# Staging buffers of their own for the first weights of a decoder layer, with a new order of casts, sines and transposes around them

### Which function is being tuned?

```python
h = rms_norm(x, g_norm[layer])                  # x (2048, 1024) on each core
proj = h @ w_in[layer]                          # w_in (1024, 7912)
(q_a, k_a, v_a, q_i, k_i, w_i, z_a, ...) = jnp.split(proj, split_at, axis=-1)
q_i = partial_rope(q_i.reshape(b, s, 8, 64), cos_a[:, :, None], sin_a[:, :, None])
k_i = partial_rope(k_i, cos_a, sin_a)
o_a = dsa_attention(q_a, k_a, v_a, q_i, k_i, w_i)   # picks 256 keys of each query by q_i, k_i, w_i
...                                             # two more mixers, the merge, the output projection
```

### What was edited?

Five staging buffers replace the two for "ki" and "qi" alone, so no load waits for a cast. On GpSimd the casts of "ki" and of the first two pieces of "qi" are placed ahead of the rotary tables, and the wait for the sines moves into the function that makes tables. The constants' part is given another range, which places the sines on ScalarE after the squares of the first three row tiles, and VectorE's last two steps of the angles after the first scaled row. In the queries the first half's transposes come at 0.3 of a round (0.4 before) and the second half's at 0.75 (0.7 before), with the evictions at the same numbers.

```diff
@@ pool_const
                 pool.wait_ge(const_ld[1].s, 16)
-                pool.wait_ge(trig_ready.s, 2)
@@ new
+        def first_weights_stage(st):
+            parts = [("ki", 0, 72)] + [("qi", s0, 128) for s0 in range(0, 512, 128)]
+            buf = ring(st, "first", [128, 8, 128], F32, 5)
+            def sp_first():
+                for m, (name, s0, n) in enumerate(parts):
+                    src, c0 = W[name][:2]
+                    sp.dma_start(out=buf[m][:, :, 0:n], in_=src[0:1024, c0 + s0:c0 + s0 + n].rearrange("(kc p) n -> p kc n", p=128)).then_inc(first_ld[m].s, 16)
+                    yield (m + 1) / 5
+            def pool_first():
+                for m, (name, s0, n) in enumerate(parts):
+                    pool.wait_ge(first_ld[m].s, 16)
+                    k = W[name][4]
+                    pool.tensor_tensor(out=wb[k][:, 0:8, s0:s0 + n], in0=buf[m][:, :, 0:n], in1=GK_NORM.unsqueeze(2).to_broadcast([128, 8, n]), op=ALU.mult).then_inc(first_done[k].s, 1)
+                    if m in (0, 4):
+                        pool.wait_ge(first_done[k].s, 1 if m == 0 else 4)
+                        pool.sem_inc(w_ready[k].s, 1)
+                    yield (m + 1) / 5
+            return {"sp": sp_first(), "pool": pool_first()}, lambda: None
@@ pool_tables
+            pool.wait_ge(trig_ready.s, 2)
@@ pe_queries
-                    yield (t + 0.4) / (N + 1)
+                    yield (t + 0.3) / (N + 1)
...
-                            yield (t + 0.7 + 0.3 * half) / (N + 1)
+                            yield (t + 0.75 + 0.25 * half) / (N + 1)
@@ act_queries
-                        yield (t + 0.4 + 0.3 * half) / (N + 1)
+                        yield (t + 0.3 + 0.45 * half) / (N + 1)
@@ the stage
-                run(part(const_stage(), -1.0, 0.02), part(rows_stage(pk), 0.0, 0.85), part(tables_stage([(CI, SI, 0, 8, None)]), 0.03, 0.04),
-                    part(load_stage(["ki", "qi"]), 0.05, 0.3), ...
+                run(part(const_stage(), -0.3, 0.13), part(rows_stage(pk), 0.0, 0.85), part(tables_stage([(CI, SI, 0, 8, None)]), 0.14, 0.15),
+                    part(first_weights_stage(pk), 0.05, 0.25), ...
```

More of the change, by code:

```diff
@@ L267, in load_stage @@
             return {"sp": sp_load(), "pool": pool_load()}, lambda: None
+        first_ld = [sig("first_ld%d" % k) for k in range(5)]
+        first_done = [sig("first_done0"), sig("first_done1")]
+        def first_weights_stage(st):
[16 more added lines that the diff above has]
+            return {"sp": sp_first(), "pool": pool_first()}, lambda: None
         def pe_weight(name):
@@ L937, in build_program @@
                 m1_t = sbt(pk, "rp_m1", [128, NT, 24], F32)
-                run(part(const_stage(), -1.0, 0.02), part(rows_stage(pk), 0.0, 0.85), part(tables_stage([(CI, SI, 0, 8, None)]), 0.03, 0.04),
-                    part(load_stage(["ki", "qi"]), 0.05, 0.3), part(index_keys_stage(pk, CI, SI, kiT, wall[:], wabs, wsgn, eyes, sgn_x, sgn_y), 0.23, 0.98),
+                run(part(const_stage(), -0.3, 0.13), part(rows_stage(pk), 0.0, 0.85), part(tables_stage([(CI, SI, 0, 8, None)]), 0.14, 0.15),
+                    part(first_weights_stage(pk), 0.05, 0.25), part(index_keys_stage(pk, CI, SI, kiT, wall[:], wabs, wsgn, eyes, sgn_x, sgn_y), 0.23, 0.98),
                     part(index_queries_stage(pk, CI, SI, wabs, qiT), 0.25, 1.0))
```

### Where does the old version spend its time?

The page is one execution under the profiler, slowest core; times in us unless marked ns, Lnnn a source line. Parts: engine busy times, 40 slices in busy tenths (PEclk is TensorE's granted clock), DMA queues, the critical chain, the costliest instruction groups (busy, mean ns, idle before and its releaser), DMA issues.

```text
span 1485.1 us, 23790 instructions; the slowest of 8 cores (1467.5 to 1485.1 us)
## 1 busy us (share of the span) xinstructions
PE 1167.0 (79%) x6760; PEld 489.1 (33%) x6829; DVE 835.8 (56%) x1375; ACT 941.6 (63%) x1442; POOL 383.5 (26%) x786
## 2 busy tenths in 40 slices
PE   1768886546289778889567779999885899999996
PEld 1442332112145222226334322222342344444432
DVE  4558889999766567765763352211234445555433
ACT  3437887999646689985467868999577332232300
POOL 2322233556536400003344450000004023223100
PEclk9888997766669799999788959999999999999999
DMA  7302101000210100003330040000004123333267
GB/s 216 111 2 58 44 16 30 1 1 22 54 40 10 38 1 1 1 1 61 85 86 1 1 114 1 1 0 1 1 1 128 29 64 79 85 92 93 79 192 240
DMA packets 118446, 77.38 MB, mean 52 GB/s; under 512 B 16560, under 2 KB 107824, under 8 KB 118320
## 3 DMA queue, kind: packets, MB, share of 16 engines
q1 hardware_dynamic: 113712, 67.47, 17.5%
q10 hardware_dynamic: 4608, 8.39, 1.5%
HBM read 67.42 MB, written 8.39 MB: 51 GB/s over the span
## 4 chain that ended last, share of the span: by engine, by line
PE 55%; ACT 13%; issue 13%; DVE 10%; DMA 4%; POOL 3%; ACTq 0%; DVEq 0%; POOLq 0%; SPq 0%
PE bank L279 33%; PE bank L874 7%; ACT sb_pT L819 5%; PE bank L889 5%; DMA sb_xres<-x 3%; PE bank L891 3%; DVE sb_scr L1094 2%; PE bank L1057 2%; PE bank L1043 2%; ACT sb_scr L1141 1%; DVE sb_bhss L1471 1%; DMA sb_stg<-w_in 1%; POOL sb_wb L260 1%; ACT sb_lnd L824 1%; PE bank L633 1%
## 5 line engine op out<-in xcount | busy, mean ns | idle before, releaser
L819 ACT ACTIVATE sb_pT<-bank 128x1024 bf16<-128x1024 f32 (+1 forms) x336 | 286.6, 904 | 43.5 <-PE bank L874 33.5
L279 PE MATMUL bank<-sb_wb,sb_hT 128*128 128x512 bf16 (+2 forms) x1003 | 212.3, 371 | 46.7 <-ACT sb_qiT L751 21.3
L279 PE MATMUL bank<-sb_hT,sb_wg 128*128 128x512 bf16 x753 | 181.8, 382 | 4.2 <-DVEq L76 3.4
L1197 DVE TENSOR_SCALAR_CACHE_REDUCE sb_scr<-sb_irow,sb_bmid 128x384 bf16<-128x384 f32 (+2 forms) x144 | 155.0, 1142 | 6.2 <-POOL sb_bmid L1148 4.5
L1752 ACT ACTIVATE sb_sg<-bank 128x512 f32<-128x512 f32 x96 | 57.2, 596 | 155.2 <-PE bank L279 149.8
L279 PE MATMUL bank<-sb_hT,sb_wb 128*128 128x512 bf16 x373 | 108.3, 451 | 53.9 <-ACT sb_yT L749 39.3
L260 POOL TENSOR_TENSOR sb_wg<-sb_stg,sb_gk 128x1024 bf16<-128x1024 f32 x24 | 48.3, 2027 | 386.0 <-DMA sb_stg<-w_in 248.1
L279 PEld LDWEIGHTS bank<-sb_wb,sb_hT 128*128 128x128 bf16 x1024 | 98.5, 107 | 147.5 <-issue 82.0
L1141 ACT ACTIVATE sb_scr<-sb_irow,sb_bmid 128x2048 bf16<-128x2048 f32 (+4 forms) x80 | 142.2, 1799 | 2.7 <-POOL sb_bmid L1148 2.6
L836 DVE TENSOR_TENSOR sb_pT<-sb_pT,sb_maskT 128x1024 bf16<-128x1024 bf16 (+3 forms) x160 | 97.3, 628 | 41.9 <-ACT sb_pT L819 41.2
L891 PE MATMUL bank<-sb_pT,sb_ones 128*64 128x512 bf16 (+3 forms) x640 | 119.9, 370 | 0.0
(11 more groups left out here) (233 smaller groups left out, 1866.2 us busy)
## 6 DMA issues: line engine op xcount, KB each, us to landing
sb_stg<-w_in SPq DMA_DIRECT2D x61, 512.0 KB, 4.7
sb_xin<-x SPq DMA_DIRECT2D x16, 512.0 KB, 7.0
sb_xres<-x SPq DMA_DIRECT2D x32, 256.0 KB, 5.2
out<-sb_oo ACTq DMA_DIRECT2D x32, 256.0 KB, 5.2
sb_stg<-w_br SPq DMA_DIRECT2D x24, 256.0 KB, 3.0
sb_stg<-w_mem SPq DMA_DIRECT2D x8, 512.0 KB, 4.5
sb_stg<-w_out SPq DMA_DIRECT2D x8, 512.0 KB, 4.9
sb_stg<-w_uq SPq DMA_DIRECT2D x18, 64.0 KB, 2.4
```

The source lines that it names most:

```text
L279: inst = pe.matmul(ps_ap, lhsT=lhs_of(kc), rhs=rhs_of(kc), start=(kc == 0), stop=(kc == kch - 1))
L819: act.activation(out=pT[n % NP][:, :, lo:hi], in_=pairs[n % 2][:, :, lo:hi], func=AF.Exp, scale=float(scale)).then_inc(at_p.s, 1)
L1197: dve.tensor_scalar(out=jv[i % 2][:, 0:(i + 1) * 128], in0=row(i), scalar1=mid[:, c:c + 1], scalar2=0.0, op0=ALU.is_ge, op1=ALU.add, accum ...
```

### What were the times without the change?

| what | value |
|---|---|
| median of 3 runs | 1486.47 us (1485.99 to 1488.6) |
| profiled execution | 1486.39 us, its span 1485.1 us |
| busy over the span | PE 1167.0, DVE 835.8, ACT 941.6, POOL 383.5 us |
| 36 to 60 us | PE 18.68, DVE 11.18, ACT 8.35, POOL 5.71 us; granted clock 0.86 |
| 60 to 112 us | PE 35.67, DVE 30.05, ACT 23.14, POOL 17.09 us; granted clock 0.88 |

### Did it help?

Change in run time: -0.52%.

The changed kernel takes 1483.49 us in the median of 20 runs against 1489.11 for the kernel before in 20 runs; the ratio is 0.9948, 95% interval 0.993 to 0.9966, a gain of about 7.7 us (5.1 to 10.4 by the interval). The profiled execution has a span of 1483.2 us on its slowest core, core 0 (core 4 before).

The account below looks back on a forecast made before the run. The bound was taken as one chain at the head: cosine, GpSimd's tables and casts, weight loads waiting for two staging buffers. Head 9.5 us plus transposes 5, called about 14 and kept as 13, gave 1473.5 us, range 1466 to 1481.

Parts of the forecast that it names:

- the last weights land near 24 us: Head of the kernel: weights landing near 24 us let the first query product start near 26.5, about 9.5 us earlier.
- The rows come earlier too: Head of the kernel: row tiles come earlier, as two of their squares no longer wait for the sines; no size given.
- the strongest way to the other side: First stage: weight loads delay row tiles five and six, lower TensorE clock loses the head start; 1490 us, no separate chance.
- The moved transposes give about 5 us: Query rounds: evicting the first half earlier saves 5 us of TensorE's 13.2 us wait; some may become waits for VectorE.
- Later stages are untouched: After the first stage: nothing changes, so the gains sum to about 14 us, of which 13 were kept.
- the term of the head (9.5): Head of the kernel: the first query product starts about 9.5 us earlier through earlier weight loads and casts.
- the term of the transposes (3.5): Query rounds: gain from the moved transposes, counted as 5 us; 3.5 is what the 13 us kept leave for it.

### Why was the prediction wrong in size?

The forecast was 1473.5 us (1466 to 1481), 13 us less than before. The measured time, 1483.49 us, is less than before, and 2.5 us above the range.

**The cause of the gain.** Before, all weights but the first two waited for casts that waited for the cosine. Over the eight cores the first query product moved from 36.0 to 30.6 us, and this is the larger part of the 7.7 us gained. It comes from untying the loads from the casts, and either half of the change does it by itself: with own buffers but the old order of sines and casts the product starts at 30.9, with the new order but the two old buffers at 30.7, and with neither (the transposes alone moved) at 35.9. What is then left is the transfer itself: the transfer engines are 95% busy from 8 to 28 us on core 0, and making the transfer shorter moved the start further (29.0 us with the later row tiles held back, 28.1 with the weights in longer contiguous runs). The rest of the gain comes from the moved transposes, with which the rounds behind that product take 71.1 us instead of 74.6.

**The step that failed: the last weights land near 24 us, so the first query product starts at 26.5, 9.5 us earlier.** The mean start of the last cast is 28.2 us, and the gain 5.4. The rate, 279 GB/s, was nearly right (277 measured from 8 to 28 us, at a busy share of 0.95 to 0.98). Wrong was to divide by it only the bytes issued up to that piece, counted as 5.75 MB (they are 5.82), and to add nothing for the start and the end:

- Loads issued behind the piece moved before it had landed: 6.87 MB by 28.64 us on core 0, 1.1 MB of it later row tiles. With the later row tiles held back it was 5.82 MB, and the mean start of the last cast fell from 28.2 to 26.6 us. The Trainium skill bears on this: by "DMA: Bandwidth & Descriptors", section "Two DMAs through the same engine are not ordered", transfers in one queue of one engine start in order but are pipelined, nothing orders transfers across the 16 engines, and the order that a kernel's author has is the completion signal. This trace agrees, with the 1.1 MB of later tiles.
- The first 8 us moved 144 GB/s instead of the 279 counted from 3 us on, about 0.25 MB or 0.9 us less (core 0). At the other end the transfers thin out before the last one is complete: with the rows held back, only about 0.1 MB moved on core 0 in the last 1.9 us ahead of the cast.
- The query weights come in contiguous runs of 512 bytes. With the same bytes in runs of 2048 the rate from 8 to 28 us was 311 GB/s, the last cast began at 25.8 and the product at 28.1 us. The Trainium skill, in "DMA: Bandwidth & Descriptors", section "Specifications", gives 512 B as the least for full line rate; here longer runs still gained 12%.

How the 4.2 us by which the last cast came late divide exactly isn't settled: holding back (1.6 us) and wide runs (2.5 us in the start of the product) were each tried alone, not together.

**The rows come earlier too: right.** The squares of row tiles five and six start at 22.1 and 24.9 us (core 0) instead of 26.1 and 30.4 (core 4 of the kernel before):

```profile
26.09 1.06 ACT L344 ACTIVATE sb_sq<-sb_xin 128x1024 bf16<-128x1024 f32 x1 [3.09 <-DMA sb_xin<-x]
...
30.43 1.06 ACT L344 ACTIVATE sb_sq<-sb_xin 128x1024 bf16<-128x1024 f32 x1 [3.19 <-DMA sb_xin<-x]
```

So the strongest way to the other side, weights that hold up those tiles and denser rounds at a lower TensorE clock, did not come about, although more was loaded at once: the granted clock in the rounds was 0.904 (mean of the cores) against 0.876 before.

**The moved transposes give about 5 us, some of which may turn into waits for VectorE: right in kind, and right in size partly by luck.** The prediction counted 5; as 9.5 and 5 are 14.5, which it called about 14, the 13 that it kept leave 3.5. With the transposes put back in the changed kernel the rounds take 74.4 us instead of 71.1; with the transposes alone moved in the kernel before, 71.6 instead of 74.6. That is 3.0 to 3.3 us. But the eviction wait lost 7.5 us on every core (13.2 to 5.7), more than counted, and most of it came back in other waits, 3.6 us as the wait of row transposes for VectorE's scaled rows (2.4 to 6.0). Between these pairs of kernels all of TensorE's waits in the rounds together fell by only 1.5 us (mean of the cores). The rest is TensorE's busy time, which the prediction did not count on: 53.7 us with the transposes put back and 51.9 in the changed kernel, 53.9 before and 52.2 with the transposes alone moved. The granted clock, the mean between the two levels of 2.4 GHz (1.00) and 1.2 (0.50), was 0.875 and 0.876 in the two kernels with the old places and 0.89 to 0.91 in all six with the new ones. Why the moved transposes come with a higher clock isn't shown.

**Later stages are untouched, so the stage's gain is the kernel's: held within the interval.** The stage ends 8.8 us earlier (110.6 to 101.8 over the cores) and the time gained is 7.7 us (5.1 to 10.4). The mean of the eight cores' spans says the same: 1472.4 us after, and 1480.0 in the runs of the kernel before that were made beside the experiments.

So of the 13 us forecast the term of the head (9.5) fell short by 4.1 us and the term of the transposes (3.5) by at most half a microsecond; the rest is within the interval.

### What carries over to other kernels?

When a wait for a buffer is removed, ask what binds next before sizing the gain: here two independent ways of freeing the loads gave the same 5 us, as both ended at the same transfers. At the head of a kernel, count the bytes that are issued behind the needed load as well as those ahead of it, the slow first microseconds and the landing, and look at the length of the runs: cutting a weight block along its rows instead of its columns brought the first product forward by 2.5 us and the end of the stage by 2.1. A wait taken away on one engine can come back as another: of 7.5 us taken from one wait, the waits together kept 1.5. So sum all waits of the engine, and look at its busy time and granted clock beside them: here these gave as much as the waits.

### What did the runs show of the hardware?

- With all eight cores loading at once, a core got 277 GB/s from 8 to 28 us with row tiles in runs of 4096 bytes and query weights in runs of 512, and 311 GB/s with these weights in runs of 2048 (means of the cores). The busy share of the transfer engines was 0.95 to 0.98 and 0.98 to 1.00.
- Short runs also held up the issuing engine. With them the issue of the fourth row tile took 4.09 us and the last weight load was issued at 16.9 us; in the kernel with wide pieces the issue of a row tile took at most 1.6 us up to the last weight load, which was issued at 10.6 us.
- A load issued 4.3 us later (21.25 instead of 16.93) landed no later (cast at 28.50 and 28.73): here early issue behind loads still under way gained nothing.
- With no load issued behind it, the last of several queued loads ended in a tail: on core 0 about 0.1 MB moved in the last 1.9 us (25.0 to 26.93), after 261 GB/s in the microsecond before.
- The same rounds of products ran at a mean granted clock of 0.876 and 0.875 with the transposes at the old places, and of 0.904 and 0.906 with the transposes moved, TensorE's busy time being 53.9, 53.7, 51.9 and 52.2 us.
